# A new order of the first loads, splits and projections of a transformer layer

**Profiler page.** How to read it: one execution, slowest core, us unless ns; L and a number is a source line. 1 busy time by engine, 2 the same in 40 slices (tenths; PEclk the granted TensorE clock), 3 DMA queues, 4 the chain that set the end, 5 groups by cost and what they waited for, 6 DMA issues and landing times.

```text
span 629.3 us, 8684 instructions; the slowest of 8 cores (608.2 to 629.3 us)
## 1 busy us (share of the span) xinstructions
PE 608.4 (97%) x3496; PEld 537.6 (85%) x3496; DVE 374.0 (59%) x537; ACT 309.6 (49%) x507; POOL 41.7 (7%) x85
## 2 busy tenths in 40 slices
PE   5999999999999999779999999999999999999996
PEld 5788898888888888668888899998989999899994
DVE  3676726545566545789765776664775464554624
ACT  4577612234355434556676484563663543534422
POOL 0003000000010000400000210000000100000001
PEclk8888888888899999989999999999999999999999
DMA  7997305232214312133049647333375556556401
GB/s 187 313 294 226 87 33 154 87 122 72 72 52 132 102 71 68 67 134 134 1 139 292 238 132 272 104 131 133 134 250 190 180 184 214 187 174 226 136 0 67
DMA packets 26455, 91.14 MB, mean 145 GB/s; under 512 B 7952, under 2 KB 8976, under 8 KB 19632
## 3 DMA queue, kind: packets, MB, share of 16 engines
q1 hardware_dynamic: 26416, 90.60, 44.7%
HBM read 89.54 MB, written 1.05 MB: 144 GB/s over the span
## 4 chain that ended last, share of the span: by engine, by line
PE 89%; DMA 4%; DVE 3%; SPq 2%; ACT 1%; issue 0%; DVEq 0%; POOLq 0%; POOL 0%; ACTq 0%
PE banks L153 26%; PE banks L154 26%; PE banks L155 26%; PE banks L1441 3%; DMA raws<-in_stream 2%; PE banks L1421 2%; DMA keys_raw<-in_w_in 2%; PE banks L1422 2%; PE banks L1431 2%; PE banks L1398 1%; SPq L463 1%; DVE mT_lo L1190 1%; PE banks L1567 0%; DVE kst L1000 0%; DVE rotated L984 0%; DVE ring_lo L1198 0%
## 5 line engine op out<-in xcount | busy, mean ns | idle before, releaser
L1198 DVE TENSOR_TENSOR ring_lo<-raws,ring_hi 128x2048 fp32r<-128x2048 f32 x51 | 115.5, 2289 | 37.5 <-ACT ring_hi L725 37.5
L153 PE MATMUL banks<-w_lo,x_hi 128*128 128x512 f32 x256 | 109.5, 428 | 5.6 <-DVE w_lo L948 5.6
L155 PE MATMUL banks<-w_hi,x_lo 128*128 128x512 f32 x256 | 107.0, 418 | 0.0
L154 PE MATMUL banks<-w_hi,x_hi 128*128 128x512 f32 x256 | 106.9, 418 | 0.0
L725 ACT ACTIVATE ring_hi<-raws 128x2048 fp32r<-128x2048 f32 x52 | 97.9, 1914 | 9.7 <-DMA raws<-in_stream 7.6
L153 PE MATMUL banks<-hT_lo,ring_hi 128*128 128x256 f32 x304 | 86.0, 283 | 0.0
L155 PE MATMUL banks<-hT_hi,ring_lo 128*128 128x256 f32 x304 | 86.0, 283 | 0.0
L154 PE MATMUL banks<-hT_hi,ring_hi 128*128 128x256 f32 x304 | 86.0, 283 | 0.0
L153 PEld LDWEIGHTS banks<-w_lo,x_hi 128*128 128x128 f32 x256 | 53.2, 208 | 16.6 <-issue 5.5
L155 PEld LDWEIGHTS banks<-w_hi,x_lo 128*128 128x128 f32 x256 | 53.1, 207 | 11.1
L154 PEld LDWEIGHTS banks<-w_hi,x_hi 128*128 128x128 f32 x256 | 53.3, 208 | 10.0
(11 more groups left out here) (221 smaller groups left out, 1186.4 us busy)
## 6 DMA issues: line engine op xcount, KB each, us to landing
raws<-in_stream SPq DMA_DIRECT2D x52, 1024.0 KB, 6.4
x_raw<-in_xT SPq DMA_DIRECT2D x16, 512.0 KB, 5.0
x_row<-in_x SPq DMA_DIRECT2D x16, 512.0 KB, 5.3
keys_raw<-in_w_in SPq DMA_DIRECT2D x12, 512.0 KB, 11.2
keys_raw<-in_w_in SPq DMA_DIRECT2D x8, 256.0 KB, 9.3
own_raw<-in_own_xT SPq DMA_DIRECT2D x4, 288.0 KB, 13.2
own_rows<-in_own_x SPq DMA_DIRECT2D x1, 1024.0 KB, 10.7
x_row<-in_mem SPq DMA_DIRECT2D x2, 512.0 KB, 4.7
```

The costliest lines, as they stand in the source:

```text
L153: pe.matmul(out, w_hi, x_lo, start=start, stop=False)
L154: pe.matmul(out, w_hi, x_hi, start=False, stop=False)
L155: return pe.matmul(out, w_lo, x_hi, start=False, stop=stop)
L1198: dve.tensor_tensor(ring_lo[ring_slot(j)], raws[raw_slot(j)], f32(ring_hi[ring_slot(j)]), ALU.subtract).then_inc(ring_lo_done, 1)
```

**Old kernel.**

| what | value |
| --- | --- |
| time, median of 3 runs | 617.97 us (617.82 to 618.45) |
| profiled execution, slowest core (core 2) | span 629.3 us |
| spans of the other cores | 608.2 to 626.8 us |
| core 5 of the same execution | span 611.1 us, mean granted TensorE clock 0.988 |
| PE busy, DVE busy, ACT busy (core 2) | 608.4 us (97%), 374.0 us (59%), 309.6 us (49%) |

**Computes.**

```python
h = _rmsnorm(x, norm_mix_pre[l])      # x: 2048 tokens x 1024
proj = h @ w_in[l]                    # 1024 x 2048: q, k, v and u, 512 columns each
k = proj[..., ATTN_WIDTH:2 * ATTN_WIDTH].reshape(B, S, DIFF_HEADS, 2, DIFF_HEAD_DIM)
v = proj[..., 2 * ATTN_WIDTH:3 * ATTN_WIDTH].reshape(B, S, DIFF_HEADS, DIFF_V_DIM)
k = _rope(k, cos, sin)
```

**Patch.** The loads of x tiles 0 and 1 are cut in halves of four chunks. The first chunk of W_K and the first half of tile 0 are loaded first, and ScalarE and VectorE split in the order in which the pieces are loaded. The row tile of x (`row_load`) and the rope tables are loaded behind the four loads of W_V, where they stood ahead of them. TensorE takes tiles 0 and 1 in turn for each chunk, where it took half a tile at a time, and runs 20 warm-up matmuls in place of 14. What ScalarE does after the last chunk of W_K (`row_square`, then `w_split(W_V)`) is as before.

```diff
 VALUE_STEPS = [(h, r, n) for r in range(2) for h in range(HEADS) for n in range(CHUNKS[r])]
 VS = {step: n for n, step in enumerate(VALUE_STEPS)}
 A_STEPS = VS[0, 1, 0]
-WARM_UP = 14
+WARM_UP = 20
 LAST_VALUES = 5
 FIRST_GAP = 8
+def x_half(t, n):
+    return 2 * n + t + 1 if t < 2 else 2 * t + n + 1
 def first_chunk(i):
...
         qT_mm, q_hi_done, q_lo_done = sem("qT_mm"), sem("q_hi_done"), sem("q_lo_done")
         kT_mm, k_hi_done, k_lo_done = sem("kT_mm"), sem("k_hi_done"), sem("k_lo_done")
         x_raw_in, x_raw_1_in, x_row_in = sem("x_raw_in"), sem("x_raw_1_in"), sem("x_row_in")
+        x_half_in = [sem(f"x_half_in{t}") for t in range(2)]
         tables_in = [sem(f"tables_in{b}") for b in range(2)]
         x_hi_done, x_lo_done, v_copied = sem("x_hi_done"), sem("x_lo_done"), sem("v_copied")
         pool_in, u_scaled, window_step = sem("pool_in"), sem("u_scaled"), sem("window_step")
...
                         sp.dma_start(w_raw[what][:, ks], a["w_in"][what][:, ks]).then_inc(w_in[n], 16)
                 def tile_load(t):
-                    if t > 1:
-                        sp.wait_ge(x_lo_done, 2 * t)
-                    sp.dma_start(raw_rows(t), a["xT"][t]).then_inc(x_raw_1_in if t == 1 else x_raw_in, 16)
+                    sp.wait_ge(x_lo_done, 2 * t)
+                    sp.dma_start(raw_rows(t), a["xT"][t]).then_inc(x_raw_in, 16)
+                def half_load(t, n):
+                    ks = X_HALVES[n]
+                    landed = (x_raw_1_in if t else x_raw_in) if n else x_half_in[t]
+                    sp.dma_start(raw_rows(t)[:, ks], a["xT"][t][:, ks]).then_inc(landed, 16)
+                def first_w_load(k):
+                    sp.dma_start(w_raw[W_K][:, k], a["w_in"][W_K][:, k]).then_inc(first_w_in[k], 16)
                 def table_load(t):
                     if t >= 2:
...
                     sp.dma_start(x_row, rows).then_inc(x_row_in, 16)
+                first_w_load(0)
+                half_load(0, 0)
                 sp.dma_start(gain_mix_pre[:], a["norm_mix_pre"]).then_inc(gain_in, 16)
-                tile_load(0)
-                for k in range(KD):
-                    if k == KD // 2:
-                        tile_load(1)
-                    sp.dma_start(w_raw[W_K][:, k], a["w_in"][W_K][:, k]).then_inc(first_w_in[k], 16)
+                half_load(1, 0)
+                for k in range(1, KD // 2):
+                    first_w_load(k)
+                half_load(0, 1)
+                half_load(1, 1)
+                for k in range(KD // 2, KD):
+                    first_w_load(k)
+                w_load(W_V)
                 row_load(("key", 0))
                 table_load(0)
-                w_load(W_V)
                 for n in range(4):
                     ks = slice(2 * n, 2 * n + 2)
                     sp.dma_start(own_raw[:, ks], a["own_xT"][:, ks]).then_inc(own_in[n], 16)
...
                     act.wait_ge(x_row_in, 16 * (KEY_ROWS.index(what) + 1))
                     square(STAT[what], x_row, x_row)
+                def x_split_half(t, n):
+                    ks = X_HALVES[n]
+                    act.activation(x_hi[t % 2][:, ks], raw_rows(t)[:, ks], ACT.Copy).then_inc(x_hi_done, 1)
                 def x_split(t):
-                    if t == 1:
-                        act.wait_ge(x_raw_1_in, 16)
-                    else:
-                        act.wait_ge(x_raw_in, 16 * max(t, 1))
-                    if t >= 2:
-                        act.wait_ge(v_mm, t - 1)
-                    for ks in X_HALVES:
-                        act.activation(x_hi[t % 2][:, ks], raw_rows(t)[:, ks], ACT.Copy).then_inc(x_hi_done, 1)
+                    act.wait_ge(x_raw_in, 16 * t)
+                    act.wait_ge(v_mm, t - 1)
+                    for n in range(2):
+                        x_split_half(t, n)
                 def q_high(r):
...
                 act.wait_ge(const_done, 1)
                 act.activation(minus_half[:], ones[:, :HEADS], ACT.Copy, scale=-0.5).then_inc(const_done, 1)
-                x_split(0)
+                act.wait_ge(x_half_in[0], 16)
+                x_split_half(0, 0)
                 act.wait_ge(gain_in, 16)
-                w_split(W_K, range(KD // 2))
-                x_split(1)
+                w_split(W_K, (0,))
+                act.wait_ge(x_half_in[1], 16)
+                x_split_half(1, 0)
+                w_split(W_K, range(1, KD // 2))
+                act.wait_ge(x_raw_in, 16)
+                x_split_half(0, 1)
+                act.wait_ge(x_raw_1_in, 16)
+                x_split_half(1, 1)
                 w_split(W_K, range(KD // 2, KD))
                 row_square(("key", 0))
                 w_split(W_V)
...
                     dve.tensor_tensor(own_lo[:, ks], own_raw[:, ks], f32(own_hi[:, ks]), ALU.subtract
                                       ).then_inc(own_lo_done, 1)
+                def x_low_half(t, n):
+                    ks = X_HALVES[n]
+                    dve.wait_ge(x_hi_done, x_half(t, n))
+                    dve.tensor_tensor(x_lo[t % 2][:, ks], raw_rows(t)[:, ks], f32(x_hi[t % 2][:, ks]), ALU.subtract
+                                      ).then_inc(x_lo_done, 1)
                 def x_low(t):
-                    for n, ks in enumerate(X_HALVES):
-                        dve.wait_ge(x_hi_done, 2 * t + n + 1)
-                        dve.tensor_tensor(x_lo[t % 2][:, ks], raw_rows(t)[:, ks], f32(x_hi[t % 2][:, ks]), ALU.subtract
-                                          ).then_inc(x_lo_done, 1)
+                    for n in range(2):
+                        x_low_half(t, n)
                 def rotate(n, bank, stat, cos_t, sin_t):
...
                 dve.wait_ge(gain_in, 16)
-                x_low(0)
-                w_low(W_K, range(KD // 2))
-                x_low(1)
+                x_low_half(0, 0)
+                w_low(W_K, (0,))
+                x_low_half(1, 0)
+                w_low(W_K, range(1, KD // 2))
+                x_low_half(0, 1)
+                x_low_half(1, 1)
                 w_low(W_K, range(KD // 2, KD))
                 w_low(W_V)
                 for t in range(TILES):
...
                 def project(t, what, bank, done, ks=range(KD)):
                     for k in ks:
                         if what == W_K and k % (KD // 2) == 0:
-                            pe.wait_ge(x_lo_done, 2 * t + 2 * k // KD + 1)
+                            pe.wait_ge(x_lo_done, x_half(t, 2 * k // KD))
                         if t == 0:
                             pe.wait_ge(w_lo_done, KD * what + k + 1)
                         last = product(pe, ps[:, bank], x_hi[t % 2][:, k], x_lo[t % 2][:, k], w_hi[what][k], w_lo[what][k],
...
                 for _ in range(WARM_UP):
                     pe.matmul(ps[:, SPREAD_BANK, :P], ones[:], ones[:], start=True, stop=True)
-                for ks in (range(KD // 2), range(KD // 2, KD)):
+                for k in range(KD):
                     for t in range(2):
-                        project(t, W_K, k_bank(t), k_mm, ks)
+                        project(t, W_K, k_bank(t), k_mm, (k,))
                 for t in range(TILES):
                     if t > 1:
                         keys(t)
```

**Predicted.** TensorE, busy through nearly the whole span, was taken to set the end, so a later head delays it. The head loses 3.6 to 5 us, later waits absorb about 0.5 us: 617.97 + 4.0, about 622.0 us, range 618.8 to 624.8.

**Outcome.** Slower: a run takes 1.2% more time than it did.

| | before | after |
| --- | --- | --- |
| time, median of 4 runs each | 618.21 us (617.82 to 618.64) | 624.28 us (622.63 to 625.90) |
| ratio, 95% interval | | 1.0119 (1.0081 to 1.0156) |
| mean span of the cores with a clock of 0.98 or more, profiled execution | 610.92 us (6 cores) | 617.85 us (8 cores) |
| row tile squared from (same cores, mean) | 18.9 us | 26.7 us |
| v of tile 0 copied from (mean) | 30.25 us | 37.55 us |

The kernel is slower: by 6.1 us by the medians, by about 7.4 us by the ratio.

A forecast was written before the change was run, and what follows sets the result against it.

The forecast's parts named there:

- The main cause: ScalarE squares the row tile before splitting W_V, and its load now stands behind all of W_V; head loses 3.6 to 5 us.
- the end of v of tile 0: TensorE's v of tile 0 ends near 33.6 us, plus up to 1.5 us for the lower clock; before, 30.01 us.
- from the landing to the first matmul of v: On ScalarE: square 1.2 us, high chunk 0.65 us, low chunk 0.69 us; landing at 24.8 us, v starts about 27.4 us.
- some 7 us: TensorE's idle time ahead of v of tile 0, which was to start at about 27.4 us.
- About 0.5 us: Part of the head's loss that later waits of TensorE on loads may absorb.
- The landing of the row tile: In the load queue the row tile takes about the fourth W_V load's former place and lands at 24.8 us.
- The lower clock: After the pause TensorE restarts at the lower clock, 12 matmuls in 4 us instead of 19, adding up to 1.5 us.
- near 20 us: When TensorE has k of tiles 0 and 1 done, begun earlier on half a tile of x and one W_K chunk.
- The way to the other side: Row tile lands well before the last W_V load, v follows k at once, time about 615 us; chance of faster 0.12.

**Why the prediction was right in its direction and too low in its size.**

Forecast were 622.0 us, between 618.8 and 624.8 us, against 617.97 us before. The changed kernel took 624.28 us in the median; its ratio of 1.0119 makes 625.3 us of 617.97 us, just above the range.

**The main cause was right.** ScalarE squares the row tile before it splits W_V, and the change moved that tile's load behind all of W_V. In the trace after, ScalarE of core 5 waits 9.42 us for the row tile (0.68 us before) and TensorE 5.7 to 7.3 us, by core, between k and v; v of tile 0 is done 7.3 us later and the mean span is 6.9 us longer. Two runs isolate it. With the row tile and the rope tables put back ahead of W_V and the rest of the change kept, the time was 1.0003 times that of before (0.9976 to 1.0031), and about 1 us of the 6.8 us in the mean span was left. With all loads in the new order but the square moved behind the split of W_V, it was 1.0026 times (0.9999 to 1.0053). The loss thus needs the late row tile, and most of it comes from the place of the square in ScalarE's program. The late row tile is not the whole of it: with the row tile and the tables moved and nothing else changed, the time was 1.0047 and, on a second chip, 1.0082 times that of before. The rest comes only with both together; the part of it that is shown is the later landing, below.

**The step that failed is the end of v of tile 0.** It was forecast at 33.6 us plus up to 1.5 us for the lower clock; v was copied at 37.55 us in the mean and at 38.99 us on core 5. Two terms of that step were too small: the row tile landed 1.9 us later than forecast in the mean, and v took 8.2 us from its first matmul to its copy where 6.2 us plus the clock's share, at most 1.5 us, were allowed. What lies between them was right: from the landing to the first matmul of v 2.6 us were forecast, and core 5 shows 2.6 us (27.76 to 30.36 us); the idle time of "some 7 us" was 7.33 us there. "About 0.5 us" for later waits was 0.4 us by the means (7.3 us at v, 6.9 us at the end).

**The landing of the row tile was set too early.** The prediction gave it the place of the fourth W_V load and 24.8 us. It landed at 25.8 to 28.0 us, 26.7 us in the mean, 27.8 us on core 5. Of the 1.9 us between, 1.1 to 1.2 us come from the rest of the change: with the row tile late but the old loads of whole x tiles, it was squared from 25.5 and 25.6 us. The cores moved 298 GB/s in the mean in 8 to 20 us of the changed kernel (280 to 311), against 329 GB/s before (305 to 350, six cores) and 328 and 324 GB/s with the late row tile alone. Over 12 us a gap of 31 GB/s is 0.37 MB, or about 1.2 us of this queue, so the rate can account for it. The loads of half tiles and the new order are the difference between these kernels, but which property of them lowers the rate was not tried. The 0.7 us that are left (25.5 against 24.8 us) stay open: the 24.8 us were an estimate of a landing that no row showed.

**The lower clock was priced too low.** The prediction let v follow VectorE at 0.69 us a chunk and added up to 1.5 us for the clock, from one window of 4 us in which 12 matmuls stand where 19 fit. Measured, v of tile 0 took 8.2 us from first matmul to copy in the mean (7.8 us in a second trace of the same kernel). On one core, with the pause filled with matmuls and the clock at full level throughout, it took 5.8 us against 8.0 us there with the plain change: 2.2 us for the clock. On core 5 the clock stayed low for longer than that window: 13 matmuls started 0.43 us apart in place of 0.23 us, from 30.36 to 36 us, which is 2.6 us. The forecast's own sum is also off: eight chunks at 0.69 us from 27.4 us end at 32.9 us and not at 33.6 us, which hides part of the missing clock price.

**k was not done near 20 us.** Its last matmul starts at 22.6 us in the mean (22.65 us on core 5), where it started at 24.4 us before. The first split of x starts later than before, at 8.0 against 6.5 us in the mean, and TensorE's first matmul of k moves only from 11.6 to 10.4 us. This didn't change the outcome, since v waited for W_V in any case; it shows that the gain at stake was under 2 us against a loss of 7 us. With the row tile put back, even that gain was lost again in waits for W_V.

**The way to the other side did not come.** The prediction's strongest rival had the row tile land well before the last W_V load. With the changed kernel's loads and the square moved behind the split, ScalarE of core 4 waited for loads of W_V up to 20.11 and 23.99 us and then for the row tile up to 27.54 us, so the row tile landed last. The Trainium skill ("DMA: Bandwidth & Descriptors", section "Queues, rings and completion order") says that each DMA engine takes descriptors in ring order, though a later one may finish its write before an earlier one. These landings fit the first half; no run here shows the order within one DMA engine.

**Open.** The slowest core, whose span is the time, has more than the head. Core 3 of the profiled execution after was at 624.0 us, 4.6 us above core 5, though its v of tile 0 was done 0.35 us earlier. Its TensorE waited 3.7 us for the split of the queries up to 83.9 us, where core 5 waited 1.2 us, and the clock was 0.70 and 0.87 in the two windows of 8 us from 80 us on. Such a wait, of 4.2 us, also stands on one core before, and one of 0 to 1.6 us on the five others that are read; what decides which core meets it was not tried.

**What to carry to other kernels.**

Before a load is moved back in a queue, look in every engine's program for the first wait on it, and for what stands behind that wait: here a side computation that takes 1.2 us held back the split of the weights that TensorE needed next. A load order and the order of the engines that use the loads have to be changed together. A start brought forward ahead of a later wait only makes the pause longer, and a pause of TensorE can have a second price in the matmuls after it: here, behind 7.33 us, they ran at half clock for 5.7 us on core 5, which cost 2.6 us.

**What was not expected of the hardware.**

- Smaller first loads were ready later. With a chunk of W_K and half an x tile (256 KB each, together as much as a whole tile) first in the queue, the first split began at 7.1 to 9.0 us, 8.0 us in the mean; with a whole tile of 512 KB first, at 6.3 to 6.7 us, 6.5 us in the mean.
- With the new order and size of the first loads the queue moved a tenth less: 298 against 329 GB/s in 8 to 20 us, and 297 GB/s with the row tile back in its place, so it is not the row tile's position that does it. Order and size were not tried apart.
- Filling the pause with matmuls that ended 1.6 to 3.0 us ahead of v kept the full clock on five cores (v in 5.8 us) and not on the other three (7.2 to 7.4 us). The length of the pause alone doesn't tell which: with the late row tile alone, v took 5.8 us behind pauses of 2.8 and 3.2 us on two cores and 7.3 us behind one of 2.4 us on a third.
